# Block-sparse outputs scaled by ScalarE, maxima split by GpSimd, constants first, projections as fillers

## The edit

1. Start: `ident` and `negtri` are loaded right behind the first rows of x; the gain, and with it the rest of the rows, comes after them. TensorE waits for both constants before its first transpose.
2. Memset wait: TensorE's wait for VectorE's memsets, at the head of a sequence, moves to the first two value products and the "gm" steps.
3. Block-sparse outputs: VectorE keeps the reciprocal, ScalarE scales ("fa", two activations for each chunk).
4. Maxima: VectorE reduces, GpSimd negates and splits (two operations in place of VectorE's two); a constant row in the keys changes its sign to match.
5. Last differential head (chunks from 112): squares and final scaling go from ScalarE and GpSimd to VectorE.
6. Order: the q and k projections of group 1 are placed ahead of unit 0; in the choice of the next step a projection yields to others by 3 places. GpSimd follows `ORDER` too, with the differential outputs of a head placed chunk by chunk.

```diff
@@ stage_plan
-        plan += spread(qk, 0.5, 35.5)
+        plan += spread(qk, 0.5 if s > 1 else -40.0, 35.5 if s > 1 else 0.0)
@@ schedule
-        name = min(now, key=lambda f: f[1])[2] if now else min(found)[2]
+        name = min(now, key=lambda f: f[1] + (3.0 if f[2] == "proj" else 0.0))[2] if now else min(found)[2]
@@ program of TensorE
         for seq in range(nseq):
-            e.wait_ge(s_vv1, 8 * (seq + 1))
...
                     if what < 2:
                         e.wait_ge(s_trc, 16 * seq + 16)
+                        e.wait_ge(s_vv1, 8 * (seq + 1))
...
                     elif pk == "gm":
                         emptied(e, seq, ("gi", g, a, b, 0))
+                        e.wait_ge(s_vv1, 8 * (seq + 1))
@@ program_act
+                elif kind == "fa":
+                    g, mp, c = what // 16, (what % 16) // 8, what % 8
+                    chs = 128 * seq + what
+                    if what % 16 == 0 and g >= 2:
+                        made(e, seq, ("yt", g - 2, 3, 0, 0))
+                    e.wait_ge(s_rl, chs + 1)
+                    for t in range(2):
+                        ins = e.activation(out=YG[g % 2][:, 2 * c + t, 64 * mp:64 * mp + 64],
+                                           in_=accumulators(what)[:, t, 1 - mp:65 - mp], func=AF.Copy,
+                                           scale=rl[what % 2][:, t:t + 1])
+                    ins.then_inc(s_fin, 1)
                 elif kind == "fb":
...
-                    for t in range(2):
+                    for t in range(2 if what < 112 else 0):
                         e.activation(out=dSQ[:, t, :], in_=dY[:, 2 * c + t, :], func=AF.Square,
                                      accum_out=dSS[f % 2][:, t:t + 1]).then_inc(s_dq, 1)
@@ program of VectorE, "fin"
                     e.reciprocal(out=r[:], in_=acc[:, :, lc]).then_inc(s_rl, 1)
+                    if g < 4:
+                        continue
                     e.wait_ge(s_rl, chs + 1)
-                    if g < 4:
-                        e.tensor_tensor(out=YG[g % 2][:, 2 * c:2 * c + 2, 64 * mp:64 * mp + 64],
-                                        in0=acc[:, :, o0:o0 + 64], in1=r[:].unsqueeze(2).to_broadcast([128, 2, 64]),
-                                        op=ALU.mult).then_inc(s_fin, 1)
@@ program of VectorE, "nm" (the two operations below went to GpSimd, in the same order)
-                    e.tensor_scalar(out=nmax[a][:, b, 0:8], in0=rm, scalar1=-1.0, scalar2=None,
-                                    op0=ALU.mult).then_inc(s_nm, 1)
-                    e.scalar_tensor_tensor(out=nmax[a][:, b, 8:16], in0=rm, scalar=-1.0, in1=nmax[a][:, b, 0:8],
-                                           op0=ALU.mult, op1=ALU.subtract).then_inc(s_nm, 1)
@@ program of GpSimd
+                elif kind == "fill" and what[0] == "nm":
...
+                    e.wait_ge(s_rm, m + 1)
+                    e.tensor_tensor(out=nmax[a][:, b, 0:8], in0=zeros[:], in1=rm, op=ALU.subtract).then_inc(s_nm, 1)
+                    e.wait_ge(s_nm, 2 * m + 1)
+                    e.tensor_tensor(out=nmax[a][:, b, 8:16], in0=rm, in1=nmax[a][:, b, 0:8],
+                                    op=ALU.add).then_inc(s_nm, 1)
@@ program of VectorE, last differential head
+                elif kind == "fb" and what >= 112:
...
+                    for t in range(2):
+                        e.scalar_tensor_tensor(out=dSQ7[:, t, :], in0=dY[:, 2 * c + t, :], scalar=1.0,
+                                               in1=dY[:, 2 * c + t, :], op0=ALU.mult, op1=ALU.mult,
+                                               accum_out=dSS[f % 2][:, t:t + 1]).then_inc(s_dq, 1)
+                elif kind == "fc" and what >= 112:
...
@@ program of SyncE
         load_rows("n", 0, 0)
+        e.dma_start(out=ident[:], in_=c_ident).then_inc(s_const, 16)
+        e.dma_start(out=negtri[:], in_=c_negtri).then_inc(s_const, 16)
         e.dma_start(out=GA[:], in_=g_pre.partition_broadcast(128)).then_inc(s_ga, 16)
-        e.dma_start(out=ident[:], in_=c_ident).then_inc(s_const, 16)
         for k in range(1, 5):
             load_rows("n", 0, k)
-        e.dma_start(out=negtri[:], in_=c_negtri).then_inc(s_const, 16)
```

More of the change, by code:

```diff
@@ L73, in _host_consts @@
         kx[h, 12], kx[h, 13], kx[h, 14], kx[h, 15] = hi, lo, hi, lo
-        kx[h, 16:18] = 1.0
+        kx[h, 16], kx[h, 17] = 1.0, -1.0
         if h < 8:
@@ L204, in attention_order @@
             due.append((u + 1, "fin", ch))
-            if ch // 16 >= 4 and UNITS[u].mp == 1:
+            if ch // 16 < 4:
+                due.append((u + 1, "fa", ch))
+            elif UNITS[u].mp == 1:
                 due += [(u + 2, "fb", ch), (u + 4, "fc", ch)]
@@ L297, in place @@
         elif kind == "fin":
-            dur = 0.54 if what < 64 else 0.6 if what % 16 < 8 else 1.05
-            done["fin", what] = self.after("dve", done["pv", CHUNK_END[what] - 1] + self.TO_PSUM, dur)
+            dur = 0.25 if what < 64 else 0.6 if what % 16 < 8 else 1.05
+            done["fin" if what >= 64 else "sums", what] = self.after("dve", done["pv", CHUNK_END[what] - 1] + self.TO_PSUM, dur)
+        elif kind == "fa":
+            done["fin", what] = self.after("act", done["sums", what], 0.54)
         elif kind == "fb":
-            done["fb", what] = self.after("act", done["fin", what], 1.57)
+            if what < 112:
+                done["fb", what] = self.after("act", done["fin", what], 1.57)
+            else:
+                done["fb", what] = self.after("act", self.after("dve", done["fin", what], 0.75), 0.65)
         elif kind == "fc":
-            done["fc", what] = self.after("pool", done["fb", what], 1.0)
+            done["fc", what] = self.after(*(("pool", done["fb", what], 1.0) if what < 112 else ("dve", done["fb", what], 0.69)))
         elif kind == "nt":
@@ L306, in place @@
         elif kind == "fill" and what[0] == "nm":
-            done[what] = self.after("dve", 0.0, 0.7)
+            done[what] = self.after("pool", self.after("dve", 0.0, 0.18), 0.6)
         elif kind == "fill":
@@ L353, in schedule @@
     while True:
-        while main and main[0][0] in ("fin", "fb", "fc"):
+        while main and main[0][0] in ("fin", "fa", "fb", "fc"):
             m.place(*main.pop(0))
@@ L463, in build @@
     ln08 = ar.alloc("ln08", [128, 1], F32)
+    zeros = ar.alloc("zeros", [128, 8], F32)
     neglam = ar.alloc("neglam", [128, 1], F32)
@@ L508, in build @@
     dYG = [ar.alloc("dYG", [128, 2, 128], F32) for _ in range(2)]
+    dSQ7 = ar.alloc("dSQ7", [128, 2, 128], BF16)
     dSQ = ar.alloc("dSQ", [128, 2, 128], BF16)
@@ L557, in build @@
     s_ks = sem("gate_weights")
-    s_nm = sem("row_maxima")
+    s_rm = sem("row_maxima")
+    s_nm = sem("row_maxima_split")
     s_md = [[[sem("max_rows_%d_%d_%d" % (i, a, hf)) for hf in range(2)] for a in range(2)] for i in range(2)]
@@ L804, in program_pe @@
                     else:
-                        e.wait_ge(s_nm, 3 * (2 * (16 * seq + 2 * g + a) + b + 1))
+                        e.wait_ge(s_nm, 2 * (2 * (16 * seq + 2 * g + a) + b + 1))
                         ins = e.transpose(out=ps[0:16, bank, :].bitcast(BF16)[:, 0:128], in_=nmax[a][:, b, :],
@@ L911, in program_act @@
     def program_act(e):
-        e.wait_ge(s_cset, 3)
+        e.wait_ge(s_cset, 4)
         def norm_scale(seq, k):
@@ L1053, in program_dve @@
         e.memset(ln08[:], float(np.log(0.8))).then_inc(s_cset, 1)
+        e.memset(zeros[:], 0.0).then_inc(s_cset, 1)
         def norm_rows(seq, k):
@@ L1120, in program_dve @@
                     r = rl[ch % 2]
-                    lc, o0 = ((0, 1), (64, 0))[mp] if g < 4 else (0, 1)
+                    lc = 64 if g < 4 and mp == 1 else 0
                     e.wait_ge(s_pv, seq * NU + CHUNK_END[ch])
-                    if ch % 16 == 0 and 2 <= g < 4:
-                        made(e, seq, ("yt", g - 2, 3, 0, 0))
+                    if g < 4 and chs >= 2:
+                        e.wait_ge(s_fin, chs - 1)
+                    if ch == 64:
+                        e.wait_ge(s_fin, chs)
                     e.reciprocal(out=r[:], in_=acc[:, :, lc]).then_inc(s_rl, 1)
+                    if g < 4:
+                        continue
                     e.wait_ge(s_rl, chs + 1)
-                    if g < 4:
-                        e.tensor_tensor(out=YG[g % 2][:, 2 * c:2 * c + 2, 64 * mp:64 * mp + 64],
-                                        in0=acc[:, :, o0:o0 + 64], in1=r[:].unsqueeze(2).to_broadcast([128, 2, 64]),
-                                        op=ALU.mult).then_inc(s_fin, 1)
-                    elif mp == 0:
+                    if mp == 0:
                         if g > 4:
@@ L1151, in program_dve @@
                     g, a, b = what[1], what[2], what[3]
-                    m = 2 * (16 * seq + 2 * g + a) + b
-                    rm = rmax[a][:, 8 * b:8 * b + 8]
                     emptied(e, seq, ("gr", g, a, 8 * b + 7, 2 * b + 1))
```

(67 more changed lines are left out.)

## What the kernel has to compute

```python
h = rms_norm(x, norm_mix_pre_g)
mq, mk, mv, dq, dk, dv, ga, gb = split(h @ w_in)       # per sequence: 2048 x 1024
ya = moba_attention(mq, mk, mv)    # 8 heads of 64: own block of 256 keys and the 3 best
                                   # earlier blocks, softmax with ALiBi, causal
yb = diff_attention(dq, dk, dv)    # 4 heads of 2 x 64: softmax(q1 k1) - lam * softmax(q2 k2), times v
yb = rms_norm(yb, diff_subln_g, 1e-5) * (1 - lam_init)
x = x + rms_norm((sigmoid(ga) * (ya @ w_a) + sigmoid(gb) * (yb @ w_b)) @ w_out, norm_mix_post_g)
h = rms_norm(x, norm_ffn_pre_g)
x = x + rms_norm((silu(h @ w_gate) * (h @ w_up)) @ w_down, norm_ffn_post_g)
```

## Where the time went without the edit

| | |
|---|---|
| time, median of 3 runs | 2816.38 us (2806.84 to 2991.84) |
| time of the profiled execution | 2809.07 us |
| its span, slowest core (all cores) | 2807.5 us (2785.8 to 2807.5) |
| TensorE busy | 2622.0 us (93%) |
| VectorE busy | 1477.1 us (53%) |
| ScalarE busy | 1406.7 us (50%) |
| GpSimd busy | 276.1 us (10%) |
| chain that ended last | TensorE 85%, VectorE 4%, issue 4%, DMA 3%, ScalarE 3% |

### Profiler output for the unedited kernel

How to read it: one execution, slowest core, us unless ns; L and a number is a source line. 1 busy time by engine, 2 the same in 40 slices (tenths; PEclk the granted TensorE clock), 3 DMA queues, 4 the chain that set the end, 5 groups by cost and what they waited for, 6 DMA issues and landing times.

```text
span 2807.5 us, 58411 instructions; the slowest of 8 cores (2785.8 to 2807.5 us)
## 1 busy us (share of the span) xinstructions
PE 2622.0 (93%) x19134; PEld 1492.3 (53%) x19360; DVE 1477.1 (53%) x2874; ACT 1406.7 (50%) x2910; POOL 276.1 (10%) x358
## 2 busy tenths in 40 slices
PE   3799999998899999999988999999989999999998
PEld 2366666777444444444444666777664444444443
DVE  4677777778234833233227777777743374222112
ACT  5367667777523854135124766777772264112111
POOL 0000011112210011001000001011121101100100
PEclk8699999999999999999998999999989999999998
DMA  7111041102332797456411114110034348854522
GB/s 163 12 13 28 11 40 17 18 6 32 57 38 39 239 162 120 113 113 109 89 54 13 32 18 40 18 18 6 2 50 61 34 165 174 115 103 97 76 45 83
DMA packets 229001, 184.09 MB, mean 66 GB/s; under 512 B 107818, under 2 KB 198444, under 8 KB 228716
## 3 DMA queue, kind: packets, MB, share of 16 engines
q0 software_dynamic: 199712, 87.05, 25.5%
q1 hardware_dynamic: 29004, 93.29, 10.6%
HBM read 233.52 MB, written 33.55 MB: 95 GB/s over the span
## 4 chain that ended last, share of the span: by engine, by line
PE 85%; DVE 4%; issue 4%; DMA 3%; ACT 3%; SPq 0%; DVEq 0%; ACTq 0%; POOL 0%; POOLq 0%
PE ps L881 21%; PE ps L894 11%; PE ps L797 9%; PE ps L710 8%; PE ps L826 8%; PE ps L759 8%; PE ps L734 6%; PE ps L843 4%; PE ps L766 4%; PE ps L855 2%; DVE pmax L1169 2%; PE ps L713 1%; PE ps L800 1%; DMA qk<-mrow 1%; DMA xin<-x 1%
## 5 line engine op out<-in xcount | busy, mean ns | idle before, releaser
L1169 DVE TENSOR_REDUCE pmax<-ps 128x1 f32<-128x512 f32 (+3 forms) x1280 | 739.6, 607 | 217.0 <-PE ps L797 138.5
L953 ACT ACTIVATE pbf<-ps 128x512 bf16<-128x512 f32 (+1 forms) x1152 | 617.5, 572 | 215.3 <-PE ps L710 152.5
L881 PE MATMUL ps<-reg,wgu 128*128 128x512 bf16 x2756 | 611.6, 380 | 3.8 <-DMA wgu<-w_up 0.6
L797 PE MATMUL ps<-qk,qk 80*128 80x512 bf16 (+3 forms) x1280 | 437.1, 359 | 37.8 <-DVE pmax L1169 18.0
L710 PE MATMUL ps<-qk,qk 82*128 82x256 bf16 (+1 forms) x2304 | 449.9, 272 | 11.4 <-DMA qk<-mrow 11.4
L881 PEld LDWEIGHTS ps<-reg,wgu 128*128 128x128 bf16 x2816 | 275.1, 98 | 329.6 <-issue 10.3
L734 PE MATMUL ps<-vv,pbf 128*128 128x65 bf16 (+1 forms) x4352 | 386.8, 209 | 21.2 <-ACT pbf L953 16.2
L734 PEld LDWEIGHTS ps<-vv,pbf 128*128 128x128 bf16 x4352 | 296.8, 99 | 84.2 <-issue 38.5
L1229 DVE TENSOR_TENSOR actT<-ps,sg 128x512 bf16<-128x512 f32 x176 | 121.8, 692 | 406.2 <-PE ps L881 391.7
L894 PE MATMUL ps<-Wd,actT 128*128 128x512 bf16 x1380 | 313.2, 388 | 6.5 <-DVE actT L1229 4.9
L759 PE MATMUL ps<-reg,wsl 128*128 128x512 bf16 x932 | 281.3, 395 | 25.6 <-DVE ind L1097 8.1
(11 more groups left out here) (104 smaller groups left out, 2470.2 us busy)
## 6 DMA issues: line engine op xcount, KB each, us to landing
xin<-x SPq DMA_DIRECT2D x58, 512.0 KB, 4.3
wgu<-w_gate POOLq DMA_DIRECT2D x44, 512.0 KB, 7.1
wgu<-w_up POOLq DMA_DIRECT2D x44, 512.0 KB, 9.0
x1s<-tst SPq DMA_DIRECT2D x32, 512.0 KB, 3.1
xin<-x1s SPq DMA_DIRECT2D x32, 512.0 KB, 4.8
y<-tst SPq DMA_DIRECT2D x32, 512.0 KB, 3.1
wsl<-w_in POOLq DMA_DIRECT2D x48, 256.0 KB, 6.5
Wd<-w_down POOLq DMA_DIRECT2D x22, 512.0 KB, 10.6
```

What stands on the lines that cost most here:

```text
L797: ins = e.matmul(ps[:, bank, 0:k1 - 512 * pc], lhsT=q[0:80, b * 128:(b + 1) * 128], rhs=kx[0:80, 512 * pc:k1], start=True, stop=not diagonal)
L881: ins = e.matmul(ps[:, b0 + up, :], lhsT=wg[:, kc, w0:w0 + 128], rhs=h2T[:, kc, cs], start=(kc == 0), stop=(kc == 7))
L953: e.activation(out=PBF[us % NPB][:, 0:w], in_=ps[:, us % 3, 0:w], func=AF.Exp).then_inc(s_exp, 1)
L1169: e.tensor_reduce(out=pmax[a][:, b, pc:pc + 1], in_=ps[:, bank, 0:nk], axis=AX.X, op=ALU.max).then_inc(s_edve, 1)
```

## On the chip

The edit cost 1.4% of the run time.

| | before | after |
|---|---|---|
| median | 2814.58 us (2806.84 to 2991.84, 4 runs) | 2855.37 us (2846.52 to 2917.68, 4 runs) |
| slowest core of the profiled execution | 2807.5 us | 2846.2 us |
| TensorE busy, share of the span | 2622.0 us, 93% | 2654.0 us, 93% |

The changed kernel takes 1.0140 times the time of before, with a 95% interval of 1.0093 to 1.0187: about 40 us slower, where 25 us faster was forecast.

A forecast was written before the change was run, and what follows sets the result against it. TensorE, busy 93% of the span, was taken to bound the kernel, so moved work pays only through its idle time. The terms summed to about -25 us from 2816, so 2791 us, range 2768 to 2813.

The forecast's parts named there:

- the projections of group 1 fill part of that: TensorE's 11 us idle between 100 and 200 us: partly filled, clock a little higher; -5 us in sequence 1, -3 in 2.
- ScalarE's scaling is off the limit: Block-sparse chunks: VectorE loses 37 us, ScalarE gains about 64, neither the limit; fewer maxima waits, more exp waits: 0 to -3 us.
- The split adds about 1 us for each map half, mostly hidden: Split of the maxima on GpSimd: about 1 us of latency for each map half, mostly hidden; +1 us.
- Start, -9 us: Start of the kernel: constants ahead let the first transpose start at about 10 us, not 20.2; rows of x limit some.
- Memset wait, -7 us: Head of the second sequence: the 8.1 us wait for memsets goes almost whole, as nothing early needs them; -7 us.
- The strongest slower way that was named: Activations ahead of exps TensorE needs: waits for `pbf` grow 0.4 us for each of 128 chunks, 51 us, giving 2842 us.

## Review

### Why the prediction was wrong

The forecast was 25 us faster, as a sum of -9 us at the start, -7 us at the head of the second sequence, -8 us for projections used as fillers, -1.5 us for ScalarE's scaling and +1 us for GpSimd's split. Measured was 1.0140 times the time of before (1.0093 to 1.0187), 40 us slower.

1. **Main cause, and the step that failed: "the projections of group 1 fill part of that", -8 us.** It looked at the projections of group 1 alone and gave the other half of that part of the change no term at all: the rule that every projection yields 3 places to other steps when the next step is chosen. That rule alone, put on the kernel before, gives 1.0126 (1.0100 to 1.0152), with attention of 638.9 and 634.5 us against 620.0 and 619.3; taken out of the changed kernel it brings 1.0140 down to 1.0064 (1.0040 to 1.0088), about 21 us. It places the projections 2 to 4 units later. TensorE's waits in attention for PSUM banks that VectorE's row maxima must empty then rise from 25.3 to 34.3 us and those for outputs that VectorE must scale from 4.2 to 15.8 us, and in the changed kernel they fall without the rule, from 36.0 to 20.2 and from 10.5 to 4.9 us (medians over the cores). In one group at full clock and with the same matmuls TensorE idles 6.1 us with the rule and 3.1 without. The profile before hinted at it: VectorE worked 150 of 200 us in that phase and TensorE 188. That projections spread early were what kept TensorE busy while VectorE caught up fits these waits, but is argued. Putting the projections of group 1 ahead of the first unit brought nothing: with them alone put back, the fronts shrank by 3.6 and 3.1 us and the time did not fall (1.0169, 1.0132 to 1.0206). Nor did they keep the clock higher: in group 0 it was 0.852 and 0.855 before and 0.821 and 0.823 after. What is left without the rule, 0.64%, lies mainly at the front of sequence 2 (43.5 us against 34.6), in group 3 (81.8 and 81.3 us against 75.2 and 76.3) and in group 7 (66.8 and 65.3 against 61.7 and 62.3).

2. **"ScalarE's scaling is off the limit", 0 to -3 us: no cost seen in one setting, 0.5% in another.** One activation of 64 columns takes 0.31 us, forecast 0.25, so 256 of them 80 us and not 64; the waits for `exp` fell all the same, 16.2 to 12.4 us. With the yield, the split, the early projections and the last head's part put back, scaling on ScalarE gave 1.0050 (1.0029 to 1.0070), and on VectorE 1.0001 (0.9991 to 1.0011). What differs most is block-sparse groups 1 and 2: 78.6 to 78.9 us each with a granted clock of 0.957 in the median core, against 74.8 to 75.2 us at 1.000. The clock falls to 0.50, the lower of its two levels, for some us after a stretch in which TensorE was busy 3.00 of 3.50 us, with no wait over 0.6 us. But the scaling does not do this alone: in the changed kernel without the yield, where ScalarE scales and the split is on GpSimd, the same groups took 74.8 to 75.0 us at 1.000. The clock was low in 3 of 32 cases there, in 28 and 29 with the scaling on ScalarE and the split on VectorE, and in 6 with both on VectorE. In the changed kernel itself it was 14. The edits also change the order of steps that the model makes: with the scaling back on VectorE 868 of the 2660 places of the list hold another step. So the 0.5% is shown for the scaling with its order and the split on VectorE; neither is shown by itself, and no run shows that the scaling cost anything in the changed kernel.

3. **"The split adds about 1 us for each map half, mostly hidden", +1 us: mis-sized at the place that counts.** TensorE waited 22.2 us for it, up to 6.4 us in group 3, where the split stood 7.4 us behind weight loads that GpSimd issued first. Its two operations are quick (0.2 us each), and in most groups it was hidden. Yet putting it back on VectorE gained nothing (2850.98 us, 1.0138), nor did issuing the loads behind it (2850.43 us, 1.0135). The second repaired group 3 (82.7 and 82.2 us down to 75.1 and 75.3), but groups 1 and 5 grew by 2.1 to 5.1 us, and TensorE's waits for the maxima's rows rose from 10.7 to 26.1 us in the median core (18.2 with the split on VectorE). With the yield out, putting the split back did shorten group 3 of sequence 2, from 81.3 to 75.5 us, and a fall of the clock in each of groups 1 and 2 of both sequences took most of that back (1.0054, 1.0032 to 1.0075, against 1.0064). The wait is real, and not a cost that can be taken off by itself.

4. **Start, -9 us: the first step happened, the gain did not.** The first transpose starts at 11.2 us and not at 20.2 (13.0 and 19.4 in the median core). But the first projection then waits 10.1 us for its weights and starts at 32.0 us, against 31.6 before; in the median core it waits 5.9 us and starts at 29.3, against 30.8. With all put back but the constants, the moved memset wait and GpSimd's order it starts at 27.6, and the first score comes 3 us earlier than before (102.7 us against 105.6); in the changed kernel it comes 1 us later, with the early projections ahead of it. I had asked what limits the first transpose and not what limits the first projection.

5. **Memset wait, -7 us: a second wait stood behind it.** The 8.1 us for the memsets became 5.2 us for VectorE's last rows of sequence 1, which read the PSUM banks that the projections need; 2.6 us are gone from that stretch.

The last head's squares and scaling on VectorE had no term in the forecast. With them put back, together with the early projections, group 7 changed by 0.6 us at most, so no cost of theirs is shown.

The strongest slower way that was named, exps held up behind the activations with 51 us of waits for `pbf`, did not happen: these waits fell. The outcome was slower for another reason, one that the prediction does not name. What stays open: the profiled execution of the kernel with only the constants, the memset wait and GpSimd's order left of the change has attention 7 to 8 us longer than that of before, mainly in groups 0, 3 and 7, at the same measured time (1.0001); no run tells whether that is more than chance in where the clock falls.

### What to carry to other kernels

In a schedule that fills one engine's gaps, a priority rule is a change of its own, and here it was the largest: ask of it first where the fillers end up and what they then share (here, by the waits, PSUM banks and VectorE), and try it alone. Ahead of counting a wait as a gain, read which wait comes next: behind the constants stood the first weights, behind the memsets the last rows of the sequence before, and the wait for the split, once removed, came back in other groups as waits for the maxima's rows. Work given to an engine that also issues loads waits for the issues, here for 7.4 us.

### What the runs showed of the hardware

TensorE's clock falls without any long pause. In a kernel with the block-sparse scaling on ScalarE and the split on VectorE, TensorE was busy 3.00 of 3.50 us and then 2.92 of 3.50 us, with no wait over 0.6 us. The granted clock fell from 1.00 to 0.50 inside the second of these stretches (0.80 in its mean), stayed at 0.50 for the next and was 0.72 in the one after. One fall costs 3.1 us in a group with the same matmuls (77.89 against 74.83 us). The Trainium skill, "TensorE: Matmul & The Clock Gate" (Part 1: The HAM clock gate), says that the default is the throttled state and activity releases it, by how busy the engine has been of late; this trace agrees in that the fall follows a thinner stretch, not a stop. Similar slumps don't always trip it: in the kernel before TensorE was busy 4.03 us from 247 to 252 us, and the clock stayed at 1.00:

```profile
247.00:252.00 5.00, 4.03 (x47) 2.50 (x44) 3.72 (x9) 2.67 (x6) 0.00 (x0) 1.00 0.00 1
252.00:257.00 5.00, 4.82 (x61) 3.61 (x62) 4.20 (x10) 2.98 (x6) 0.00 (x0) 1.00 0.02 3
```

What decides between the two is not shown. But it can come out nearly the same way on every core: with the scaling on ScalarE and the split on VectorE the clock was below 0.99 in 28 of 32 cases (two groups of two sequences on 8 cores), without the yield and with the split on GpSimd in 3, with both on VectorE in 6 (the order of steps differs between them too). So an edit that removes waits can be paid for by the clock in groups that it was not meant for: there two groups took 78.6 us each in place of 75.0.
